# Order of three VectorE products, of two modulation products against a transfer, and of chunk 1's gates, in a two-layer hybrid decoder trunk

## The chip, the cores and the metric

The program runs on one Trainium2 chip, on all 8 cores. Each core computes one sequence of the batch (1 x 2048 tokens, width 1024) through both layers, and no core talks to another. The metric is device time in microseconds (us) of the slowest core.

## What is computed

Each of two layers is a token-mixing sub-layer and a gated convolutional feed-forward sub-layer, both conditioned by a vector c. Cut to what matters here:

```python
mod = silu(c) @ W_ada + b_ada            # shift1, scale1, gate1, shift2, scale2, gate2
h = RMSNorm(x) * (1 + scale1) + shift1
proj = h @ w_in                          # pool | retention q,k,v,g | linear attention q,k,v,a,g
y_pool = causal_multiscale_pool(u_pool)
y_ret  = silu(r_g) * head_rms(chunkwise_retention(rq, rk, rv))
log_alpha = log_sigmoid(g_a @ gla_wa2 + gla_ba) / 16
y_gla  = silu(g_g) * head_rms(chunked_gla(gq, gk, gv, log_alpha)) * gla_norm_g
x += gate1 * (concat(y_pool, y_ret, y_gla) @ w_out)
h = RMSNorm(x) * (1 + scale2) + shift2
a, g = split(causal_depthwise_conv(h @ w_up))
x += gate2 * ((silu(g) * a) @ w_down)
```

## The kernel before

x stays in SBUF for the whole run. The order of work is written out by hand for every engine, and the engines meet at counting semaphores. Nothing reorders it: an instruction that waits holds everything behind it on its engine, DMA issues on POOL and SP included.

**Mixer.** 16 chunks of 128 tokens, in iterations t; iteration t computes attention of chunk t, projects chunk c = t+1 (n counts chunks over both layers), and from t = 2 on multiplies by w_out for the pair of chunks before. Norms are done for pairs of chunks ("duos").

- PE in `pe_iter`: scores (L770), gate logits `p_gl` (L778), first half of w_out (L744), in layer 0 three modulation products (L662), state update (L807), output (L818, L819), projections (L735) around the cumulated gates (`pe_cs`, L751 and L754), second half of w_out, pooling, eight transposes of queries and keys (`pe_tr`, L722, which waits for `v_qkg`), one more projection, six transposes of the output (L895, which wait for `v_y`), the last projection.
- VectorE in `dve_iter`: mask (L1398), w_out's residual (L1390), for every second t the normed input h of the next duo (8 instructions, L1406), state (L1417), rotary (L1421 to L1425), sum of squares (L1428), **y1** = output times 1/rms (L1431, reads PSUM), **qkg** = queries and keys times their cumulated gates (L1435, reads PSUM), **y** = y1 times the silu gate (L1438, reads two tiles in SBUF), w_out's residual again, copies of the transposed queries and keys (L1444, L1446, `v_tr`, for which the next scores wait), copy of the transposed output (L1454).
- POOL (GpSimd) in `pool_iter`: rotary factors (L545), three steps that split the log gates in bf16 parts (L549, L551, L553), state (L563, L565), two copies of the gated keys into `kpad` (L577, which wait for `v_qkg`). Right behind these copies stands, at odd t from 1 to 11, the normalization **n1** of a whole duo (L583, 128x2048), at even t the three sums of squares L590, L592, L594, which wait for ScalarE's square `a_sq`.
- ScalarE in `act_iter`: exp, log, log of the gate logits (L1110 to L1113), exponentials of the cumulated gates (L1123 to L1125), `sqO` (L1128), v (L1131), 1/rms of the heads (L1134, L1136), squares (L1146), silus (L1157, L1173).

Layer 0's first chunk has a prologue of its own, `pe_begin`: projections as the parts of w_in arrive, gates of chunk 0, its transposes.

**Feed-forward.** Two halves of 1024 tokens. In each, 22 steps j of w_up (L945), convolution on ScalarE and VectorE, POOL's product (L614); then 8 output blocks m of w_down (L965), two matmul groups each. Parts of w_down are loaded by `pool_wd` into a ring of three, for block m+3 when block m is done.

**Layer 1's modulation** is made in layer 0's feed-forward without PE: SP loads 48 rows of ada_w (L414, ring of three), POOL multiplies them by silu(c) (`pool_am`, L600), ScalarE sums them (`act_am`, L1245). In the first half products 0 to 18 stand behind steps j of w_up, 19 to 23 behind block m = 5; in the second half 24 to 42 behind the steps, and 43 to 47 in block m = 0, in front of `pool_wd` for block 4.

Of the kernel before, what the change touches and what calls it, by code (L numbers as in the profile page):

```python
# [139 lines left out]
def build(nc):  # L140
# [391 lines left out]
    def pool_h2(e, l, du):  # L532
# [3 lines left out]
        g_h2.up(ins)  # L536

    def pool_iter(e, l, t):
        g = 16 * l + t
        n = g + 1  # L540
        par = (t + 1) % 2
        if 0 <= t + 2 < 16:

            e.wait_ge(v_rb.sem, nn(n))
            g_F.up(e.tensor_tensor(F[:, t % 2], cstab[:, t + 2].unsqueeze(2).broadcast_to([128, 2, 8, 24]),  # L545
                                   fac.unsqueeze(1).unsqueeze(3).broadcast_to([128, 2, 8, 24]), ALU.mult))
        if in_c(t):
            e.wait_ge(a_sph.sem, n + 1); e.wait_ge(a_spb.sem, n + 1)
            g_sp.up(e.tensor_tensor(spb, spb, sp3[:, 0, :, 0:48], ALU.subtract))  # L549
            e.wait_ge(g_sp.sem, 3 * n + 1)  # L550
            g_sp.up(e.tensor_copy(sp3[:, 1, :, 0:48], spb))  # L551
            e.wait_ge(g_sp.sem, 3 * n + 2)
            g_sp.up(e.tensor_tensor(sp3[:, 2, :, 0:48], spb, sp3[:, 1, :, 0:48], ALU.subtract))  # L553
# [12 lines left out]
        if t in (13, 14):  # L566
            pool_h2(e, l, t - 13)
        if t == 15:
            pool_n2(e, l, 3)
        for i in mods(l, t):  # L570
            if i + 3 < QN[l + 1]:
                pool_mod(e, i + 3)
        if in_c(t):
            e.wait_ge(v_rot.sem, n + 1); e.wait_ge(v_qkg.sem, n + 1); e.wait_ge(p_ds.sem, nn(n))

            for a in range(2):
                ins = e.tensor_copy(kpad[:, 4 * a:4 * a + 4, :].rearrange("p (b h) d -> p b (h d)", h=2).rearrange("p b (x d) -> p b x d", d=64)[:, :, 0:4:3, 0:48],  # L577
                                    qkt[:, 8 * a + 4:8 * a + 8, 0:48].rearrange("p (b h) d -> p b h d", h=2))
# [23 lines left out]
    def pool_ffn(e, l):  # L602
        e.wait_ge(p_wo.sem, 32 * (l + 1)); e.wait_ge(v_x.sem, 64 * (l + 1)); e.wait_ge(a_pm.sem, 16 * (l + 1)); e.wait_ge(g_rbf.sem, 16 * (l + 1))
        for hf in range(2):
# [4 lines left out]
            for j in range(NJ):  # L609
                J = 22 * r + j  # L610
                if J + 3 < 44 * (l + 1):
                    pool_wu(e, J + 3)
                e.wait_ge(a_silu.sem, J + 1)
                g_act.up(e.tensor_tensor(actb[:, j, :], Y[:, j % 2, 0, :], Y[:, j % 2, 1, :], ALU.mult))  # L614
                if l == 0 and j < 19:
                    pool_am(e, 24 * hf + j)
# [10 lines left out]
            for m in range(8):  # L627
# [6 lines left out]
                if r == 0 and m == 5:  # L634
                    e.wait_ge(v_n2.sem, 6)
                    for i in range(19, 24):
                        pool_am(e, i)
                if r == 1 and m < 7:
                    for k in ((0, 1), (2,), (3,), (4,), (5,), (6,), (7,))[m]:
                        pool_win(e, 1, k)  # L640
                if r == 1 and m == 0:
                    for i in range(43, 48):
                        pool_am(e, i)
# [43 lines left out]
    def pe_begin(e):  # L687
# [14 lines left out]
        e.wait_ge(a_ga.sem, 1)  # L702
        p_gl.up(e.matmul(ps[6][:, 256:448], gaT[:, 0:128], wa2b, start=True, stop=True))
        e.wait_ge(v_rb.sem, 1)
        pe_proj(e, 1, 256, 640, 5, p_qkr)
        e.wait_ge(d_cbt.sem, 16)
        pe_cs(e, 0, ps[7], 0)
        pe_tr(e, 0)
        e.wait_ge(a_v.sem, 1)
        pe_proj(e, 1, 640, 1024, 2)  # L710
        pe_proj(e, 1, 1792, 2176, 3, p_v)

    def pe_ga(e, du, bank):
# [43 lines left out]
    def pe_iter(e, l, t):  # L757
        g = 16 * l + t
        c = t + 1
# [13 lines left out]
        if in_c(t):  # L773
# [3 lines left out]
            e.wait_ge(v_tr.sem, nn(n))  # L777
            p_gl.up(e.matmul(ps[6][:, 0:192], gaT[:, 128 * (c % 2):128 * (c % 2) + 128], wa2b, start=True, stop=True))  # L778

# [15 lines left out]
        if len(mods(l, t)):  # L795
            e.wait_ge(v_mod.sem, 2)
            e.wait_ge(v_yt.sem, nn(g))
# [30 lines left out]
        if in_c(t):  # L828
# [13 lines left out]
            if g > 0:  # L842
                pe_proj(e, c, 640, 1024, 2)
            pe_cs(e, n, ps[6], 192)
            if g > 0:
# [247 lines left out]
    def act_n2rs(e, l, du):  # L1093
# [4 lines left out]
        a_n2rs.up(e.activation(rstd, lnv, AF.Exp, scale=-0.5))  # L1098

    def act_iter(e, l, t):  # L1100
        g = 16 * l + t
        c = t + 1
        n = 16 * l + c
        if in_c(t):

            e.wait_ge(p_gl.sem, n + 1)
            if t == -1:
                e.wait_ge(v_zero.sem, 1)
            gl = ps[6][:, 256:448] if n == 0 else ps[6][:, 0:192]
            a_e1.up(e.activation(spb, gl.rearrange("p (h d) -> p h d", h=4), AF.Exp, scale=-1.0))  # L1110
            e.wait_ge(a_e1.sem, n + 1)
            a_sph.up(e.activation(sp3[:, 0, :, 0:48], spb, AF.Ln, bias=onec, scale=1.0))
            a_spb.up(e.activation(spb, spb, AF.Ln, bias=onec, scale=1.0))  # L1113
        if 13 <= t < 16:
# [5 lines left out]
        if in_c(t):  # L1120
            e.wait_ge(p_cs.sem, n + 1); e.wait_ge(v_qkg.sem, n); e.wait_ge(g_R.sem, nn(n - 1))
            cs = ps[7][:, 0:194] if n == 0 else ps[6][:, 192:386]
            e.activation(ebn[:, 0:192], cs[:, 0:192], AF.Exp, bias=lnscc, scale=-1.0 / 16.0)  # L1123
# [67 lines left out]
    def act_ffn(e, l):  # L1191
# [5 lines left out]
        for hf in range(2):  # L1197
# [4 lines left out]
            for j in range(NJ):  # L1202
# [181 lines left out]
    def dve_wo(e, l, t, b):  # L1384
# [3 lines left out]
        for i in range(2):  # L1388
            xs = xrows(m0 + i, tk, 256)
            v_x.up(e.scalar_tensor_tensor(xs, ps[4 + b][:, 256 * i:256 * i + 256], modT[:, l, 16 + m0 + i:17 + m0 + i], xs, ALU.mult, ALU.add))  # L1390

    def dve_iter(e, l, t):
        g = 16 * l + t
# [7 lines left out]

        if t == -3 or (t >= 0 and ga_duo(t) is not None):
            du = 0 if t == -3 else ga_duo(t)
            e.wait_ge(g_n1.sem, 8 * l + du + 1); e.wait_ge(p_gg.sem, nn(16 * l + 2 * du - 2)); e.wait_ge(p_ga.sem, nn(8 * l + du - 1))
            for k in range(KC):
                ins = e.tensor_scalar(hT[:, du % 2, k, :], xn[:, k, :], a12[:, l, 0, k:k + 1], modT[:, l, k:k + 1], ALU.mult, ALU.add)  # L1406
            v_h.up(ins)
        if in_t(t):
# [32 lines left out]
        if in_c(t):  # L1441
# [95 lines left out]
```

## Time and profile before

| | us |
|---|---|
| median of 3 runs | 1598.4 (1597.32 to 1650.32) |
| the profiled execution's own time | 1598.23 |
| its span, slowest core (core 4) | 1597.0 |
| spans of the 8 cores | 1583.8 to 1597.0 |
| PE busy | 1470.5 (92%) |
| VectorE busy | 991.5 (62%) |
| ScalarE busy | 822.8 (52%) |
| POOL busy | 811.7 (51%) |

The span lies roughly so, in us from its start: prologue to 87; mixer of layer 0 to 361; its feed-forward to 831, with the second half's w_down from 747 on; mixer of layer 1 to 1119; its feed-forward and the final norm to 1597. "Idle before, and its releaser" says how long an engine stood still ahead of an instruction, and what it waited for last. A line of a timeline may merge several instructions of one source line (x8); its second number is then from the first's start to the last's end. TensorE's granted clock is given as a share of 2.4 GHz.

### The profile page before, as it was taken

The numbers are of one execution on the slowest core, as the hardware profiler recorded it, in microseconds if no ns is written. First come the engines' busy times: TensorE is split into PE (matmuls) and PEld (weight loads), VectorE is DVE, ScalarE is ACT, GpSimd is POOL, SyncE is SP. The second block draws the span as 40 slices with busy tenths as digits, with TensorE's granted clock in tenths as the row PEclk, the third lists the DMA queues.
The fourth block names the chain that finished last, engine by engine and source line by source line (L and its number), as shares of the span: only waits on it lengthen the run. The fifth ranks groups of instructions, "written<-read, shape, count | busy, mean of one in ns | idle before, by whom it ended". The sixth has DMA issues, their size and how long they took to land.

```text
span 1597.0 us, 29592 instructions; the slowest of 8 cores (1583.8 to 1597.0 us)
## 1 busy us (share of the span) xinstructions
PE 1470.5 (92%) x10154; PEld 849.7 (53%) x10239; DVE 991.5 (62%) x1368; ACT 822.8 (52%) x1419; POOL 811.7 (51%) x714
## 2 busy tenths in 40 slices
PE   0479999989999999999897999998999999999998
PEld 0357777764444444444345677776444444444457
DVE  6556776777777327776125677677777632777545
ACT  3365566655666317776116566664554420666432
POOL 3456665565776446776544555556334450334301
PEclk9989999999999999999999999999999999999999
DMA  9973441028767448774781000002644542644362
GB/s 278 187 177 68 77 78 15 2 45 166 155 150 153 81 107 151 150 154 94 134 159 44 2 2 1 2 2 41 103 76 73 79 88 44 109 76 74 48 170 107
DMA packets 40273, 148.60 MB, mean 93 GB/s; under 512 B 5568, under 2 KB 5824, under 8 KB 38208
## 3 DMA queue, kind: packets, MB, share of 16 engines
q0 software_dynamic: 26304, 90.31, 35.2%
q1 hardware_dynamic: 13392, 54.03, 10.5%
q10 hardware_dynamic: 432, 2.36, 0.4%
q8 instruction: 87, 1.43, 0.4%
q14 instruction: 58, 0.48, 0.1%
HBM read 228.58 MB, written 8.39 MB: 148 GB/s over the span
## 4 chain that ended last, share of the span: by engine, by line
PE 73%; DMA 8%; DVE 8%; issue 4%; ACT 4%; POOL 2%; DVEq 0%; ACTq 0%; SPq 0%; POOLq 0%
PE ps L945 35%; PE ps L735 12%; PE ps L965 11%; PE ps L744 5%; PE ps L1024 3%; DMA arena<-w_up 2%; DMA arena<-w_in 2%; DMA arena<-ada_w 2%; DVE arena L1406 1%; PE ps L722 1%; DMA arena<-w_down 1%; DVE arena L1428 1%; PE ps L730 1%; DVE arena L1424 1%; DMA arena<-ada_t 1%
## 5 line engine op out<-in xcount | busy, mean ns | idle before, releaser
L945 PE MATMUL ps<-arena 128*128 128x512 bf16 x2728 | 598.8, 380 | 7.0 <-DMA arena<-w_up 2.7
L945 PEld LDWEIGHTS ps<-arena 128*128 128x128 bf16 x2784 | 272.0, 98 | 333.0 <-issue 5.4
L614 POOL TENSOR_TENSOR arena<-arena 128x1024 bf16<-128x1024 f32 x88 | 207.2, 2354 | 275.2 <-ACT arena L1249 275.2
L1490 DVE SCALAR_TENSOR_TENSOR arena<-ps,arena 128x1023 f32<-128x1023 f32 x176 | 225.7, 1283 | 149.7 <-ACT arena L1241 149.6
L735 PE MATMUL ps<-arena 128*128 128x384 bf16 (+1 forms) x1736 | 297.6, 325 | 1.4 <-ACT arena L1125 1.1
L1491 DVE SCALAR_TENSOR_TENSOR arena<-ps,arena 128x1022 f32<-128x1022 f32 x176 | 225.5, 1281 | 18.4
L735 PEld LDWEIGHTS ps<-arena 128*128 128x128 bf16 x1736 | 166.2, 99 | 89.8 <-issue 8.0
L1241 ACT ACTIVATE arena<-ps,arena 128x1022 f32<-128x1022 f32 (+1 forms) x176 | 212.1, 1205 | 0.2 <-issue 0.2
L965 PE MATMUL ps<-arena 128*128 128x512 bf16 x904 | 201.6, 381 | 6.5 <-DMA arena<-w_down 4.9
L1510 DVE SCALAR_TENSOR_TENSOR arena<-ps,arena 128x512 f32<-128x512 f32 (+2 forms) x80 | 50.7, 642 | 219.2 <-PE ps L965 157.0
L965 PEld LDWEIGHTS ps<-arena 128*128 128x128 bf16 x924 | 90.5, 98 | 114.2 <-issue 8.3
L744 PE MATMUL ps<-arena 128*128 128x256 bf16 x1024 | 123.7, 276 | 9.7 <-ACT arena L1180 6.5
L1240 ACT ACTIVATE arena<-ps,arena 128x1 f32<-128x1 f32 x176 | 52.3, 347 | 145.6 <-PE ps L945 145.6
L600 POOL TENSOR_TENSOR arena<-arena 128x1024 f32<-128x1024 f32 x48 | 112.9, 2360 | 12.9 <-DMA arena<-ada_t 10.3
L744 PEld LDWEIGHTS ps<-arena 128*128 128x128 bf16 x1024 | 100.3, 99 | 26.0 <-issue 10.7
L1249 ACT ACTIVATE arena<-arena 128x1024 f32<-128x1024 f32 x88 | 93.0, 1056 | 13.9 <-DVE arena L1491 13.9
L530 POOL TENSOR_TENSOR arena<-arena 128x2048 f32<-128x2048 f32 x16 | 73.7, 4605 | 24.0 <-DVE arena L1381 15.0
L577 POOL COPY arena<-arena 128x192 bf16<-128x192 bf16 x64 | 34.1, 560 | 99.9 <-DVE arena L1435 99.9
L1237 ACT COPY arena<-ps 128x2 f32<-128x2 f32 x88 | 14.2, 162 | 133.9 <-PE ps L945 133.9
L1390 DVE SCALAR_TENSOR_TENSOR arena<-ps,arena 128x256 f32<-128x256 f32 x128 | 55.4, 476 | 34.8 <-PE ps L744 34.8
L1245 ACT ACTIVATE arena<-arena 128x1024 f32<-128x1024 f32 x48 | 50.7, 1057 | 45.3 <-POOL arena L600 45.3
L1024 PE MATMUL ps<-arena 128*128 128x128 bf16 (+2 forms) x657 | 70.3, 268 | 2.8 <-DMA arena<-w_down 2.5
(189 smaller groups left out, 1895.7 us busy)
## 6 DMA issues: line engine op xcount, KB each, us to landing
arena<-w_up POOLq DMA_DIRECT2D x88, 512.0 KB, 6.5
arena<-ada_t SPq DMA_DIRECT2D x48, 512.0 KB, 4.1
arena<-w_down POOLq DMA_DIRECT2D x32, 704.0 KB, 9.4
arena<-w_in POOLq DMA_DIRECT2D x16, 644.0 KB, 19.2
arena<-ada_w SPq DMA_DIRECT2D x16, 512.0 KB, 15.6
arena<-ada_w POOLq DMA_DIRECT2D x32, 256.0 KB, 6.7
outT<-arena SPq DMA_DIRECT2D x7, 1024.0 KB, 3.9
arena<-xT SPq DMA_DIRECT2D x6, 1024.0 KB, 7.1
```

Of the source, the lines that this page charges most:

```text
L530: g_n2.up(e.tensor_tensor(dst, X[:, du], rstd.unsqueeze(1).broadcast_to([128, KC, 256]), ALU.mult))
L600: g_am.up(e.tensor_tensor(adar[i % 3], adar[i % 3], crow, ALU.mult))
L614: g_act.up(e.tensor_tensor(actb[:, j, :], Y[:, j % 2, 0, :], Y[:, j % 2, 1, :], ALU.mult))
L735: ins = e.matmul(ps[bank][:, 0:c1 - c0], hT[:, c // 2 % 2, k, 128 * (c % 2):128 * (c % 2) + 128], Win[:, k, c0:c1], start=(k == 0), stop=( ...
L744: ins = e.matmul(ps[4 + b][:, 256 * i:256 * i + 256], Wout[:, k, (m0 + i) * 128:(m0 + i + 1) * 128], yT[:, (t - 2) // 2 % 2, k, :], start= ...
L945: ins = e.matmul(pair(u)[:, 512 * tb:512 * tb + 512], wu[:, J % 3, k, 128 * q:128 * q + 128], src[:, k, :], start=(k == 0), stop=(k == KC ...
L965: ins = e.matmul(ps[6 + tb], w[:, j, :], actb[:, j, 512 * tb:512 * tb + 512], start=(j == 0), stop=(j == NJ - 1))
L1024: ins = e.matmul(b[:, 0:w_], w[:, j, :], actb[:, j, c0:c0 + w_], start=(j == 0), stop=(j == NJ - 1))
L1241: a_y.up(e.activation(Y[:, j % 2, q, 2 * hf:1024], pair(u)[:, 2 * hf:1024], AF.Identity, bias=col(("cb", l), ch, 1), scale=c2))
L1249: a_silu.up(e.activation(Y[:, J % 2, 1, :], Y[:, J % 2, 1, :], AF.Silu))
L1490: chain(e, e.scalar_tensor_tensor(Yb[:, 1:1024], P[:, 0:1023], col(("cw", l), 44 + ch, 1), Yb[:, 1:1024], ALU.mult, ALU.add))
L1491: v_conv.up(e.scalar_tensor_tensor(Yb[:, 2:1024], P[:, 0:1022], col(("cw", l), ch, 1), Yb[:, 2:1024], ALU.mult, ALU.add))
```

## The change

1. `dve_iter`: qkg stands ahead of y1, so the order is sum of squares, qkg, y1, y (before: sum of squares, y1, qkg, y).
2. Modulation products: 0 to 21 and 24 to 45 behind the steps of w_up; 22 and 23 in block m = 5; 46 and 47 in block m = 1 of the second half, behind `pool_wd` for block 4 and one part of layer 1's w_in. ScalarE's sums follow.
3. Layer 0, chunk 1: its gate logits are made in the prologue (in bank 7), its gates on ScalarE and POOL in iteration -1, its cumulated gates on PE at the end of the prologue; chunk 0's cumulated gates move from bank 7 to bank 6. Iteration 0 then does none of this. The modulation products of PE wait for the read of bank 7.
4. Both layers: h of duo 1 is made at the end of iteration -1 and no longer in iteration 0 behind the mask.

```diff
+    def pool_gate(e, n):
+        e.wait_ge(a_sph.sem, n + 1); e.wait_ge(a_spb.sem, n + 1)
+        ... the three steps as before
@@ pool_iter
-        if in_c(t):
-            ...
+        if in_c(t) and n != 1:
+            pool_gate(e, n)
@@ pool_iter, behind the kpad copies
             g_kp.up(ins)
+            if n == 0:
+                pool_gate(e, 1)
@@ pool_ffn
-                if l == 0 and j < 19:
+                if l == 0:
                     pool_am(e, 24 * hf + j)
...
-                    for i in range(19, 24):
+                    for i in range(22, 24):
                         pool_am(e, i)
...
-                if r == 1 and m == 0:
-                    for i in range(43, 48):
+                if r == 1 and m == 1:
+                    for i in range(46, 48):
                         pool_am(e, i)
@@ pe_begin
         p_gl.up(e.matmul(ps[6][:, 256:448], gaT[:, 0:128], wa2b, start=True, stop=True))
+        p_gl.up(e.matmul(ps[7][:, 0:192], gaT[:, 128:256], wa2b, start=True, stop=True))
...
-        pe_cs(e, 0, ps[7], 0)
+        pe_cs(e, 0, ps[6], 256)
...
+        e.wait_ge(v_tr.sem, 1)
+        pe_cs(e, 1, ps[6], 192)
@@ pe_iter
         if len(mods(l, t)):
-            e.wait_ge(v_mod.sem, 2)
+            e.wait_ge(v_mod.sem, 2); e.wait_ge(a_e1.sem, 2)
...
-            pe_cs(e, n, ps[6], 192)
+            if n != 1:
+                pe_cs(e, n, ps[6], 192)
@@ act_iter
+        if n == 0:
+            act_gate(e, 1, ps[7][:, 0:192])
...
-                if l == 0 and 1 < j < 21:
+                if l == 0 and j > 1:
                     act_am(e, 24 * hf + j - 2)
@@ dve_iter
-        if t == -3 or (t >= 0 and ga_duo(t) is not None):
+        if t == -3 or (t > 0 and ga_duo(t) is not None):
+            dve_h(e, l, 0 if t == -3 else ga_duo(t))
...
             v_ss.up(e.tensor_reduce(ss, ...))
+        if in_c(t):
+            e.wait_ge(p_qkg.sem, n + 1); e.wait_ge(a_eb.sem, n + 1)
+            v_qkg.up(e.tensor_tensor(qkt[:, 8:16, 0:48], ps[4][:, 0:384]..., ebn..., ALU.mult))
         if in_t(t):
             e.wait_ge(a_rs.sem, g + 1)
             v_y1.up(e.tensor_tensor(sqO..., O01..., rs8..., ALU.mult))
-        if in_c(t):
-            e.wait_ge(p_qkg.sem, n + 1); e.wait_ge(a_eb.sem, n + 1)
-            v_qkg.up(...)
         if in_t(t):
             e.wait_ge(v_y1.sem, g + 1); e.wait_ge(a_sgr.sem, g + 1); e.wait_ge(a_sgg.sem, g + 1); e.wait_ge(p_yt.sem, g)
             v_y.up(e.tensor_tensor(ybuf, sqO, sg[:, t % 2], ALU.mult))
...
+        if t == -1:
+            dve_h(e, l, 1)
```

## Rows read from the trace of the kernel before

**Rows 1.** Waits of PE: engine, line waited for: us in total, times, longest.
```profile
PE ps L722 <- DVE arena L1435: 13.3, 16, 1.8
PE ps L965 <- DMA arena<-w_down: 4.9, 1, 4.9
```
**Rows 2.** Timeline of VectorE, iteration 5 of layer 0: start, us, engine, line, what.
```profile
184.49 0.96 DVE L1431 TENSOR_TENSOR arena<-ps,arena 128x768 f32<-128x768 f32 x1 [0.91 <-ACT arena L1136]
185.36 0.55 DVE L1435 TENSOR_TENSOR arena<-ps,arena 128x384 bf16<-128x384 f32 x1
185.83 0.95 DVE L1438 TENSOR_TENSOR arena<-arena 128x768 bf16<-128x768 f32 x1
```
**Rows 3.** Timeline of POOL, the same iteration.
```profile
186.10 1.17 POOL L577 COPY arena<-arena 128x192 bf16<-128x192 bf16 x2 [4.09 <-DVE arena L1435]
187.24 4.52 POOL L583 TENSOR_TENSOR arena<-arena 128x2048 f32<-128x2048 f32 x1
```
**Rows 4.** Timeline of PE, the same iteration.
```profile
180.78 3.63 PE L735 MATMUL ps<-arena 128*128 128x384 bf16 x24
...
188.07 0.50 PE L895 MATMUL ps<-arena 128*128 128x128 bf16 x6
```
**Rows 5.** Timelines of VectorE and POOL, iteration -1 of layer 1.
```profile
837.37 4.62 DVE L1424 TENSOR_TENSOR arena<-arena 128x192 bf16<-128x192 f32 x1 [0.24 <-DVE arena L1422]
...
842.22 0.56 DVE L1435 TENSOR_TENSOR arena<-ps,arena 128x384 bf16<-128x384 f32 x1
...
837.26 4.51 POOL L557 TENSOR_TENSOR arena<-arena 128x2048 f32<-128x2048 f32 x1
842.97 0.63 POOL L577 COPY arena<-arena 128x192 bf16<-128x192 bf16 x2 [1.20 <-DVE arena L1435]
```
**Rows 6.** Instructions by line: count, duration ns min/median/max; idle before L1438.
```profile
L1424 DVE TENSOR_TENSOR arena<-arena x32: 357/360/4615, 74.2 to 1087.2; 128x192 bf16<-128x192 f32 x32
...
L583 POOL TENSOR_TENSOR arena<-arena x12: 4508/4517/4524, 117.6 to 1042.6; 128x2048 f32<-128x2048 f32 x12
...
  DVE arena L1431: 0.6, 2
```
**Rows 7.** Timelines of VectorE and POOL, layer 0's iterations 13 and 4.
```profile
311.89 2.22 DVE L1424 TENSOR_TENSOR arena<-arena 128x192 bf16<-128x192 f32 x1 [0.24 <-DVE arena L1422]
...
309.37 4.52 POOL L530 TENSOR_TENSOR arena<-arena 128x2048 f32<-128x2048 f32 x1
...
164.64 0.54 DVE L1422 TENSOR_TENSOR arena<-ps,arena 128x384 f32<-128x384 f32 x1
...
164.57 0.83 POOL L563 TENSOR_TENSOR arena<-arena 128x384 f32<-128x384 f32 x1 [2.23 <-DVE arena L1417]
```
**Rows 8.** PE behind a 3.2 us stall; busy time by stretch, granted clock third from right.
```profile
123.77 2.59 PE L744 MATMUL ps<-arena 128*128 128x256 bf16 x14 [3.22 <-ACT arena L1180]
...
124.00:126.00 2.00, 2.00 (x14) 1.50 (x12) 0.00 (x0) 0.28 (x1) 1.30 (x3) 0.60 0.00 0
126.00:128.00 2.00, 2.00 (x40) 1.82 (x39) 1.09 (x3) 0.00 (x0) 0.14 (x1) 0.55 0.04 8
```
**Rows 9.** Timelines in layer 1: VectorE, iteration 0, and PE, iteration 4.
```profile
859.40 0.56 DVE L1435 TENSOR_TENSOR arena<-ps,arena 128x384 bf16<-128x384 f32 x1 [0.82 <-PE ps L735]
...
929.78 0.61 PE L722 MATMUL ps<-arena 128*128 128x128 bf16 x8 [0.68 <-DVE arena L1435]
```
**Rows 10.** Timelines of PE and POOL, w_down of layer 0's second half.
```profile
756.86 28.65 PE L965 MATMUL ps<-arena 128*128 128x512 bf16 x129 [0.57 <-DVE arena L1510]
790.40 11.13 PE L965 MATMUL ps<-arena 128*128 128x512 bf16 x44 [4.89 <-DMA arena<-w_down]
...
781.74 0.59 POOL L499 DMA_DIRECT2D arena<-w_down  x1
```
**Rows 11.** Busy time by stretch, there; last two columns: DMA share and GB/s.
```profile
764.00:770.00 6.00, 6.00 (x29) 2.72 (x28) 0.75 (x1) 3.05 (x6) 4.11 (x2) 1.00 0.98 144
770.00:776.00 6.00, 5.95 (x28) 2.74 (x28) 0.75 (x1) 0.00 (x0) 0.00 (x0) 1.00 1.01 197
```
**Rows 12.** Timeline of PE, iteration 0 of layer 0.
```profile
92.59 3.42 PE L735 MATMUL ps<-arena 128*128 128x256 bf16 x16 [1.05 <-ACT arena L1125]
98.20 0.61 PE L722 MATMUL ps<-arena 128*128 128x128 bf16 x8 [1.76 <-DVE arena L1435]
```

More of the change, by code:

```diff
@@ L536, in pool_h2 @@
         g_h2.up(ins)
+    def pool_gate(e, n):
+        e.wait_ge(a_sph.sem, n + 1); e.wait_ge(a_spb.sem, n + 1)
+        g_sp.up(e.tensor_tensor(spb, spb, sp3[:, 0, :, 0:48], ALU.subtract))
+        e.wait_ge(g_sp.sem, 3 * n + 1)
+        g_sp.up(e.tensor_copy(sp3[:, 1, :, 0:48], spb))
+        e.wait_ge(g_sp.sem, 3 * n + 2)
+        g_sp.up(e.tensor_tensor(sp3[:, 2, :, 0:48], spb, sp3[:, 1, :, 0:48], ALU.subtract))
     def pool_iter(e, l, t):
@@ L546, in pool_iter @@
                                    fac.unsqueeze(1).unsqueeze(3).broadcast_to([128, 2, 8, 24]), ALU.mult))
-        if in_c(t):
[L548 to L553, printed above, removed]
+        if in_c(t) and n != 1:
+            pool_gate(e, n)
         if st_duo(t - 1) is not None and t < 0:
@@ L777, in pe_iter @@
             e.wait_ge(v_tr.sem, nn(n))
-            p_gl.up(e.matmul(ps[6][:, 0:192], gaT[:, 128 * (c % 2):128 * (c % 2) + 128], wa2b, start=True, stop=True))
+            if n != 1:
+                p_gl.up(e.matmul(ps[6][:, 0:192], gaT[:, 128 * (c % 2):128 * (c % 2) + 128], wa2b, start=True, stop=True))
         if 13 <= t < 16:
@@ L843, in pe_iter @@
                 pe_proj(e, c, 640, 1024, 2)
-            pe_cs(e, n, ps[6], 192)
+            if n != 1:
+                pe_cs(e, n, ps[6], 192)
             if g > 0:
@@ L1098, in act_n2rs, with act_gate @@
         a_n2rs.up(e.activation(rstd, lnv, AF.Exp, scale=-0.5))
+    def act_gate(e, n, gl):
+        e.wait_ge(p_gl.sem, n + 1); e.wait_ge(v_zero.sem, 1); e.wait_ge(g_sp.sem, 3 * n)
+        a_e1.up(e.activation(spb, gl.rearrange("p (h d) -> p h d", h=4), AF.Exp, scale=-1.0))
+        e.wait_ge(a_e1.sem, n + 1); e.wait_ge(p_cs.sem, n)
+        a_sph.up(e.activation(sp3[:, 0, :, 0:48], spb, AF.Ln, bias=onec, scale=1.0))
+        a_spb.up(e.activation(spb, spb, AF.Ln, bias=onec, scale=1.0))
     def act_iter(e, l, t):
@@ L1103, in act_iter @@
         n = 16 * l + c
-        if in_c(t):
[L1106 to L1113, printed above, removed]
+        if in_c(t) and n != 1:
+            act_gate(e, n, ps[6][:, 256:448] if n == 0 else ps[6][:, 0:192])
         if 13 <= t < 16:
@@ L1121, in act_iter @@
             e.wait_ge(p_cs.sem, n + 1); e.wait_ge(v_qkg.sem, n); e.wait_ge(g_R.sem, nn(n - 1))
-            cs = ps[7][:, 0:194] if n == 0 else ps[6][:, 192:386]
+            cs = ps[6][:, 256:450] if n == 0 else ps[6][:, 192:386]
             e.activation(ebn[:, 0:192], cs[:, 0:192], AF.Exp, bias=lnscc, scale=-1.0 / 16.0)
@@ L1216, in act_ffn @@
                 if l == 0:
-                    for i in range(19, 24):
+                    for i in range(20, 24):
                         act_am(e, i)
             elif l == 0:
-                for i in range(43, 48):
+                for i in range(44, 48):
                     act_am(e, i)
@@ L1390, in dve_wo, with dve_h @@
             v_x.up(e.scalar_tensor_tensor(xs, ps[4 + b][:, 256 * i:256 * i + 256], modT[:, l, 16 + m0 + i:17 + m0 + i], xs, ALU.mult, ALU.add))
+    def dve_h(e, l, du):
+        e.wait_ge(g_n1.sem, 8 * l + du + 1); e.wait_ge(p_gg.sem, nn(16 * l + 2 * du - 2)); e.wait_ge(p_ga.sem, nn(8 * l + du - 1))
+        for k in range(KC):
+            ins = e.tensor_scalar(hT[:, du % 2, k, :], xn[:, k, :], a12[:, l, 0, k:k + 1], modT[:, l, k:k + 1], ALU.mult, ALU.add)
+        v_h.up(ins)
     def dve_iter(e, l, t):
@@ L1400, in dve_iter @@
             dve_wo(e, l, t, 0)
-        if t == -3 or (t >= 0 and ga_duo(t) is not None):
[L1403 to L1407, printed above, removed]
+        if t == -3 or (t > 0 and ga_duo(t) is not None):
+            dve_h(e, l, 0 if t == -3 else ga_duo(t))
         if in_t(t):
@@ L1428, in dve_iter @@
             v_ss.up(e.tensor_reduce(ss, sqO.rearrange("p (h v) -> p h v", h=8), AX.X, ALU.add))
+        if in_c(t):
+            e.wait_ge(p_qkg.sem, n + 1); e.wait_ge(a_eb.sem, n + 1)
+            v_qkg.up(e.tensor_tensor(qkt[:, 8:16, 0:48], ps[4][:, 0:384].rearrange("p (c d) -> p c d", c=8), ebn.rearrange("p (c d) -> p c d", c=8), ALU.mult))
         if in_t(t):
@@ L1432, in dve_iter @@
                                     rs8.rearrange("p (b h) -> p b h", b=2).unsqueeze(3).broadcast_to([128, 2, 4, 96]), ALU.mult))
-        if in_c(t):
-            e.wait_ge(p_qkg.sem, n + 1); e.wait_ge(a_eb.sem, n + 1)
-            v_qkg.up(e.tensor_tensor(qkt[:, 8:16, 0:48], ps[4][:, 0:384].rearrange("p (c d) -> p c d", c=8), ebn.rearrange("p (c d) -> p c d", c=8), ALU.mult))
         if in_t(t):
```

## The prediction, on record before the changed kernel was run

> **What bounds the kernel now.** The page's first part comes first: PE is busy for 92% of the span, so what counts is PE's idle time and who ends it. The list of waits gives PE's idle time by releaser. Two of its lines are what this change aims at: the eight transposes waited 16 times, 13.3 us in all, for qkg, and the matmuls of w_down waited once, 4.9 us, for a transfer [rows 1]. Next come the timelines of one iteration on three engines. The reader is to see who stands behind whom: in an odd iteration VectorE runs y1, qkg and y in one row without a gap [rows 2]; POOL waits for qkg, makes two copies, and then starts n1, an instruction of 4.5 us [rows 3]; PE waits for y with the output's transposes [rows 4]. y starts 0.27 us before POOL's copies. Nothing in the code makes it so; it comes from y following qkg at once.
>
> **The swap, odd iterations with n1.** POOL and VectorE can block each other. In layer 1's iteration -1, n1 began at 837.26 and ran to 841.77; L1424, a VectorE product of two SBUF tiles, began 0.11 us later and took 4.62 us, to 841.99 [rows 5], where its median is 0.36 [rows 6]. In iteration 13 the same line took 2.22 us, ending 0.2 us after POOL's 4.5 us instruction [rows 7]. A product with one operand in PSUM is not held: L1422 kept its 0.54 us beside POOL's L563, and that its 0.83 [rows 7]. The copies took 0.63 us with VectorE idle [rows 5] and 1.17 us beside y [rows 3]. y has two SBUF operands as L1424 has; y1 and qkg read PSUM.
>
> Now the order qkg, y1, y in iteration 5. PE's projections end at 180.78 + 3.63 = 184.41 [rows 4], so qkg runs from about 184.5 to 185.1 and y1 from 185.0 to 185.9. POOL takes up qkg 0.19 us after its end (842.97 against 842.22 + 0.56) [rows 5], copies for 0.63, and starts n1 at 185.9. y must now wait for y1's end, with three waits more behind it. Directly behind y1 it stood twice before (iteration 15 of each layer, with no qkg), and idled 0.6 / 2 = 0.3 us [rows 6]. So it would start at 186.2, 0.3 us after n1, and ends where n1 lets it: 185.9 + 4.5 + 0.8 = 191.2, instead of 186.78. The order of the two does not hang on the time at which qkg starts: from there, by these rows, n1 is 0.56 + 0.19 + 0.6 = 1.35 us away and y 0.47 + 0.96 + 0.3 = 1.73. PE's transposes of the output, at 188.07 before [rows 4], go at 191.3: 3.3 us later. Late next are VectorE's copies behind y, which release the next scores, so nothing catches up. L583 runs 12 times [rows 6]: 12 x 3.3 = **+39.6**.
>
> The Trainium skill, page "SBUF — State Buffer", section "Who interferes with whom", says that a VectorE instruction with two SBUF inputs and a GpSimd instruction that reads SBUF exclude each other, that whoever issues first keeps the shared pair for the whole instruction, and that one with at most one SBUF input outside the 2-port modes does not take part. By that rule the sum is the one above; by a reading in which y1 too slows POOL's copies, to 1.17, y would be first and the 39.6 would be zero. The trace has no y1 beside such a copy, and the rows on L1424 agree with the rule.
>
> A stall of that length also costs clock. After 3.22 us of idle PE's granted clock was 0.60 and 0.55 in the next two stretches of 2 us [rows 8], that is 0.8 + 0.9 = 1.7 us of full speed lost, at the lower of its two levels, 1.2 GHz. PE will have idled 3.3 to 3.6 us each time. The bounds are 0 and 1.7 each; I take 1.3, nearer to the row of the same length: 12 x 1.3 = **+15.6**.
>
> **The swap elsewhere.** At even iterations POOL's next instruction waits for ScalarE's square, which ends after y has begun, and qkg no longer waits for y1. Of the 13.3 us [rows 1], 0.7 us an iteration in layer 1 [rows 9] and the last iterations of both layers are such waits. I leave out 1.8 (layer 0's iteration 0, below) and some 3.4 that lie in odd or PE-bound iterations; of the 8 left I take 6: **-6**, bounds -8 and -3. In layer 1's iteration 0 qkg waits for PE, to 859.40 [rows 9], and y1 used that wait. There, by ScalarE's timeline, the square is ready, so POOL's 2.1 us sum starts at 860.75, y wants 861.1, and ends at 863.7 where PE wants it at 862.3: **+1.5**.
>
> **w_down ahead of two products.** PE idled 4.89 us until the transfer issued at 781.74 had landed, and then ran 44 matmuls in 11.13 us; 129 took 28.65 before, so 44 take 9.8 [rows 10]. In the new order the issue follows block m = 1, at about 767, behind three transfers of 2.0 MB in all. Between 764 and 776 the DMA moved 144 and 197 GB/s [rows 11], some 170, so 2.8 MB from 765 end near 782, before 756.86 + 28.65 = 785.5 where PE asks. **-6.3** (4.9 and the 1.4 of slower matmuls); if it comes as late as 790, 0. The three products more behind the steps are hidden: POOL idles over 4 us before each of the last two steps, and the small transfers and w_down's first issue go 2.4 us later, ten us before their block.
>
> **Chunk 1 in the prologue.** Today PE waits in iteration 0 for POOL's gates and then, 1.76 us, for qkg; its transposes start at 98.20 [rows 12]. In the new order the gates (3 instructions on ScalarE, 3 on POOL, 2.9 us in all) lie under the projections that PE runs to 87.2, and h under them too. The mask ends 0.6 us later, as h stands ahead of it. PE's projections, at 92.59 today, start when the output's matmuls end, near 90.6; with their 3.4 us [rows 12] qkg is ready at 94.7 and the transposes start at 94.9: **-3.3**, bounds -4.5 and 0. ScalarE's table load and w_out scaling go 1.2 us later there, under PE's work. In layer 1 only h moves: 0.
>
> **Sum.** 39.6 + 15.6 - 6 + 1.5 - 6.3 - 3.3 = +41.1. The profiled execution took 1598.23 (span 1597.0, 1.2 around it), 0.2 under the median: 1598.2 + 41.1 = 1639.3.
>
> **Rivals.**
> 1. n1 holds y, but the clock stays up: 1639.3 - 15.6 = 1623.7. For it: the pause is hardly longer than the one in the rows, which is only one. Against it: that one cost the full 1.7.
> 2. Faster: y gets in before n1, since POOL's copies are slower beside y1 than alone, or POOL takes qkg up later. It decides at 0.4 us between the two starts. Then 1598.2 - 8 - 6.3 - 3.3 = 1580.6. Against it: no PSUM product was seen to slow POOL [rows 7].
> 3. The transfer does not come earlier in effect, since w_in's parts now fill the queue ahead of it: 1639.3 + 6.3 = 1645.6. The DMA's share of 0.98 and 1.01 [rows 11] speaks for it, 3 us of margin against it.
>
> **Chances.** Forecast 0.62; rival 1 0.18; rival 2 0.12; rival 3 0.05; slower still 0.03. The range leaves out rival 2 and the last: 1617 (rival 1 with -8 for the even iterations, and the prologue's -4.5) to 1656 (1.7 us of clock each time, 20.4; -3 for the even iterations; w_down without its clock, -4.9). A measurement of this kernel tells some 2% from no change, 32 us, so the bounds lie at 1566.4 and 1630.4. Rivals 1 and 2 are within 2%, and a tenth of the forecast's own spread: 0.35. Slower by over 2%: 0.64. Faster: 0.01.
>
> **What would show it.** In the new trace L1438's duration should be near 5 us 12 times, each beginning some 0.3 us after an L583; PE's waits should list L895 behind L1438 with some 40 us and L722 behind L1435 near 3; PE's clock should drop in every second iteration. The line of L965 behind w_down should be gone, and the transposes of layer 0's iteration 0 should start near 95. If L1438 stays at 0.95, the forecast is wrong from its largest term on, and rival 2 holds.

## The result, and the profile after

The changed kernel is slower: the ratio of its time to that of the kernel before is 1.030, 95% interval 1.027 to 1.033. The median over its four runs is 1725.75 us (1646.91 to 1826.89), against 1624.36 us (1597.32 to 1729.02) for the kernel before beside it. In some executions, whatever the kernel, the cores of one die show a lower granted clock and take longer (two of these four did, 1826.89 and 1803.54, at 0.85 to 0.88), so that this median says nothing of the change, and the ratios here leave such executions out. The other executions of the changed kernel took 1644.37, 1646.91 and 1647.96; the profiled one is that of 1646.91, and it stands 48.7 us above the profiled run before, 1598.23.

The list of all cores of the changed kernel, where only the last two of the eight and the dies' medians are shown; nothing sets one core apart:

```profile
core 6: 1645.6 us, clock 0.977
core 7: 1638.3 us, clock 0.980
die 0 (median of its cores): 1640.0 us, clock 0.979
die 1 (median of its cores): 1639.6 us, clock 0.979
```

PE's waits in the changed kernel, slowest core (us in total, times, longest us). The line for the output's transposes behind y has grown from 1.7 us to the largest but one; the transposes behind qkg, 13.3 us before [rows 1], are at 3.0; w_down is gone from the front of its block; waits for modulation weights (none on core 4 before, 0.8 us at most on the others) have come in:

```profile
PE ps L905 <- DVE arena L1451: 42.3, 13, 4.3
PE ps L667 <- DMA arena<-ada_w: 5.0, 4, 2.5
PE ps L724 <- DVE arena L1401: 3.0, 6, 0.9
PE ps L730 <- DVE arena L1444: 3.0, 4, 1.1
```

All instructions of y and of n1 (duration min/median/max in ns, first and last start):

```profile
L1451 DVE TENSOR_TENSOR arena<-arena x32: 958/973/4943, 96.5 to 1154.5; 128x768 bf16<-128x768 f32 x32
...
  DVE arena L1447: 9.9, 32
...
  PE ps L905: 42.3, 13
```

```profile
L588 POOL TENSOR_TENSOR arena<-arena x12: 4496/4509/4512, 117.8 to 1087.2; 128x2048 f32<-128x2048 f32 x12
```

y now waits 0.31 us for y1 in every iteration. This is iteration 5 of layer 0, the one of [rows 2] to [rows 4]: VectorE, POOL and PE (start, duration, and in brackets the idle time before).

```profile
196.54 0.56 DVE L1444 TENSOR_TENSOR arena<-ps,arena 128x384 bf16<-128x384 f32 x1 [1.01 <-PE ps L743]
197.01 0.95 DVE L1447 TENSOR_TENSOR arena<-ps,arena 128x768 f32<-128x768 f32 x1
198.27 4.94 DVE L1451 TENSOR_TENSOR arena<-arena 128x768 bf16<-128x768 f32 x1 [0.31 <-DVE arena L1447]
```

```profile
197.29 0.64 POOL L580 COPY arena<-arena 128x192 bf16<-128x192 bf16 x2 [3.11 <-DVE arena L1444]
197.88 4.51 POOL L588 TENSOR_TENSOR arena<-arena 128x2048 f32<-128x2048 f32 x1
```

```profile
199.69 0.49 PE L743 MATMUL ps<-arena 128*128 128x384 bf16 x2
203.46 0.79 PE L905 MATMUL ps<-arena 128*128 128x128 bf16 x6 [3.28 <-DVE arena L1451]
```

n1 starts at 197.88, y at 198.27, 0.39 us too late; the two starts are 0.38 to 0.39 apart in all twelve iterations. n1 keeps its 4.51 us and ends at 202.39; y ends at 203.21, 0.82 after it. PE stands still for 3.28 us. The stretches of 2 us on PE's clock (PE, PEld, DVE, ACT, POOL busy; then PEclk, DMA share, GB/s):

```profile
202.00:204.00 2.00, 0.54 (x6) 0.57 (x7) 2.00 (x4) 0.00 (x0) 1.90 (x2) 0.88 0.00 0
204.00:206.00 2.00, 2.00 (x11) 1.16 (x9) 1.64 (x4) 0.37 (x1) 0.00 (x0) 0.50 0.00 0
206.00:208.00 2.00, 2.00 (x15) 1.39 (x14) 0.42 (x1) 0.86 (x2) 0.00 (x0) 0.77 0.03 8
```

0.50 is the lower level, 1.2 GHz: from 204 on 1.0 + 0.46 us of full speed are lost while PE works. It does not fall each time: on core 6 the clock is at 0.50 to 0.57 from some 2 to 4 us behind nine of the twelve stalls, and at 1.00 behind three (those that end at 317.5, 983.2 and 1092.5). In two of the twelve, iteration 1 of either layer, PE waited 4.30 us instead of 3.28.

Where the time went, from PE's first instruction of each stage, as the mean of cores 4 to 7 of each profile, in us. The same four cores are taken in every kernel below:

| stage | before | after |
|---|---|---|
| the first transposes (in the prologue) to layer 0's first w_up product (mixer 0) | 278.5 | 307.2 |
| to layer 1's first gate product (feed-forward 0) | 466.6 | 460.9 |
| to layer 1's first w_up product (mixer 1) | 287.2 | 312.8 |
| to the last block (feed-forward 1) | 390.2 | 390.6 |
| last block, first to last product | 78.9 | 78.5 |

The two mixer stages take 28.7 and 25.6 us more, feed-forward 0 takes 5.7 less; the other two are as they were. Mixer 0 so holds the prologue's second half. The first transposes themselves come at 81.9 before and 83.3 after; in the other kernels they come between 81.2 and 83.2, with the prologue's edit and without it.

### The profile page after: what moved, and what is told of

Its sections match the earlier page's. It is cut to its first block, busy times and chain, and to the rows that moved or that the text cites. A ratio compares the mean times of both kernels' runs of the same rounds, so it can differ in the third digit from the quotient of the medians.

```text
span 1645.6 us, 29698 instructions; the slowest of 8 cores (1634.3 to 1645.6 us)
## 1 busy us (share of the span) xinstructions
PE 1488.0 (90%) x10154; PEld 856.1 (52%) x10239; DVE 1040.3 (63%) x1368; ACT 823.3 (50%) x1419; POOL 807.6 (49%) x714
## 4 chain that ended last, share of the span: by engine, by line
PE 76%; DVE 9%; DMA 7%; issue 4%; ACT 3%; POOL 1%; DVEq 0%; SPq 0%; ACTq 0%; POOLq 0%
PE ps L955 35%; PE ps L743 13%; PE ps L975 12%; PE ps L752 5%; DVE arena L1451 4%; PE ps L1034 3%; DMA arena<-ada_w 3%; DMA arena<-w_in 2%; DVE arena L1447 1%; DVE arena L1406 1%; PE ps L905 1%; DMA arena<-w_up 1%; PE ps L778 1%; PE ps L738 1%; DVE arena L1392 1%
## 5 line engine op out<-in xcount | busy, mean ns | idle before, releaser
L743 PE MATMUL ps<-arena 128*128 128x384 bf16 (+1 forms) x1736 | 306.5, 331 | 0.3 <-issue 0.3
L1525 DVE SCALAR_TENSOR_TENSOR arena<-ps,arena 128x512 f32<-128x512 f32 (+2 forms) x80 | 50.7, 643 | 212.1 <-PE ps L975 150.3
L1260 ACT ACTIVATE arena<-arena 128x1024 f32<-128x1024 f32 x88 | 93.0, 1056 | 11.7 <-DVE arena L1506 11.7
L1451 DVE TENSOR_TENSOR arena<-arena 128x768 bf16<-128x768 f32 x32 | 78.8, 2461 | 9.9 <-DVE arena L1447 9.9
L540 POOL TENSOR_TENSOR arena<-arena 128x192 f32<-128x192 f32 x32 | 17.9, 559 | 130.2 <-ACT arena L1115 130.2
L1401 DVE SCALAR_TENSOR_TENSOR arena<-ps,arena 128x256 f32<-128x256 f32 x128 | 55.4, 476 | 35.7 <-PE ps L752 35.7
```

Source lines behind the costliest of these rows:

```text
L743: ins = e.matmul(ps[bank][:, 0:c1 - c0], hT[:, c // 2 % 2, k, 128 * (c % 2):128 * (c % 2) + 128], Win[:, k, c0:c1], start=(k == 0), stop=( ...
L1260: a_silu.up(e.activation(Y[:, J % 2, 1, :], Y[:, J % 2, 1, :], AF.Silu))
L1451: v_y.up(e.tensor_tensor(ybuf, sqO, sg[:, t % 2], ALU.mult))
```

## Experiments

**One edit at a time.** e1 takes the swap out of the changed kernel and leaves all else of the change; e2 puts the swap alone into the kernel before. The edit shown is e1's; e2's is the same the other way round.

```diff
-        if in_c(t):
-            e.wait_ge(p_qkg.sem, n + 1); e.wait_ge(a_eb.sem, n + 1)
-            v_qkg.up(e.tensor_tensor(qkt[:, 8:16, 0:48], ps[4][:, 0:384]...
         if in_t(t):
             e.wait_ge(a_rs.sem, g + 1)
             v_y1.up(...)
+        if in_c(t):
+            e.wait_ge(p_qkg.sem, n + 1); e.wait_ge(a_eb.sem, n + 1)
+            v_qkg.up(e.tensor_tensor(qkt[:, 8:16, 0:48], ps[4][:, 0:384]...
```

> The changed kernel with y1 ahead of qkg again; all else of the change kept. If the collision of y with n1 is the whole loss, VectorE's product y takes 0.95 us in all 32 iterations, PE waits for it about 2 us in all, and the time is 1586 to 1592: the profiled kernel before (1598) less the w_down wait (6 to 8 us) and at most 5 of the prologue. Rival: the other two edits cost too (the transfers of modulation weights that PE waits for, 4 to 5 us in the changed kernel's list of waits): 1595 or more.

Measured: median 1592.35 us, ratio 0.996 (0.994 to 0.997). PE's wait for qkg is back, and y is at its old duration:

```profile
PE ps L730 <- DVE arena L1448: 15.5, 16, 2.4
```

```profile
L1451 DVE TENSOR_TENSOR arena<-arena x32: 947/948/1206, 96.2 to 1098.5; 128x768 bf16<-128x768 f32 x32
```

> The kernel before with qkg ahead of y1 and nothing else changed. If the swap carries the loss by itself: y near 4.9 us in 12 iterations, each some 0.3 us behind n1, and about 1598 + 12 x 4.6 = 1653 (3.3 us of stall and 1.3 to 1.7 of clock each, nothing given back at the even iterations). Rival: the loss needs the other edits as well, by which POOL or the prologue runs earlier: 1635 or less.

Measured: median 1653.36, ratio 1.034 (1.032 to 1.036), the expected value. By stages its mixers take 307.2 and 313.9. The line that e1 lacks is here:

```profile
PE ps L895 <- DVE arena L1438: 43.1, 15, 4.3
```

So the whole loss is the swap's: with the other parts around it (after less e1) 30.7 us in mixer 0 and 25.6 in mixer 1, 56.3 in all; by itself (e2 less before) 28.7 and 26.7, 55.4. The rest of the change is a gain of 6.6 us by e1's median beside its own runs of the kernel before (1598.9), and of some 8 by the stages.

**Is it n1?** e3 keeps the changed kernel, swap included, and lets n1 start only behind y. Nothing is taken away; POOL alone waits.

```diff
-            e.wait_ge(a_rstd.sem, du + 1); e.wait_ge(g_sqs.sem, du + 1)
+            e.wait_ge(a_rstd.sem, du + 1); e.wait_ge(g_sqs.sem, du + 1); e.wait_ge(v_y.sem, g + 1)
```

> The changed kernel in which POOL's n1 waits for y of the same iteration; the order qkg, y1, y stays. If what costs is that y stands behind n1, all 12 long y are gone and the time is 1586 to 1593, as without the swap; PE's wait for y falls from 42 us to 2. Rival: the swap costs by delaying y1 and y themselves, whatever POOL does: above 1620.

Measured: median 1589.28, ratio 0.994 (0.992 to 0.996). One wait on POOL takes 58 us off the changed kernel. POOL pays 17.4 us for it, which nobody waits for:

```profile
L1451 DVE TENSOR_TENSOR arena<-arena x32: 957/958/1207, 96.2 to 1096.1; 128x768 bf16<-128x768 f32 x32
...
  POOL arena L588: 17.4, 12
  PE ps L905: 1.9, 4
```

The mixers take 275.1 and 283.8. Against these the changed kernel's cost of the collision is 32.1 + 29.0 = 61.1 us, 5.1 each time. PE's busy and idle time in the two stages divides it: PE idles 40.4 us more in the changed kernel, and is busy 20.8 us longer with the same matmuls, which is the clock. And against e1 (276.5 and 287.2) the swap without collision is worth 1.4 + 3.4 = 4.8.

**How much of it is clock?** e4 is the changed kernel with 16 more matmuls, a projection computed twice over whose results are thrown away, ahead of the wait for y in each odd iteration up to 11. y is as late as before.

```diff
+        if in_t(t) and t % 2 == 1 and t <= 11:
+            for _ in range(2):
+                pe_proj(e, c, 2192, 2576, 3)
```

> The changed kernel with 16 extra matmuls of 384 columns (2.6 us) on PE, in the 12 iterations with n1, ahead of the transposes that wait for y; their results are overwritten. They do no useful work and lie in the stall of 3.3 us. If a part of the loss is the clock, which fell to its lower level after each stall (0.50 in a 2 us stretch, 1.7 us lost), the time falls in spite of the added work, by 12 x 1.3 to 12 x 1.7, to 1627 to 1632. Rival: the lower clock behind the stalls is hidden or comes anyway: 1645 to 1650.

Measured: median 1632.13, ratio 1.021 (1.020 to 1.023). More work, and 15.6 us less time than the changed kernel by the two mixer stages (297.5 and 306.9): 1.3 us each time (9.7 us in mixer 0 and 5.9 in mixer 1). PE's wait for y shrinks to 11.8 us, and the clock stays up through the same pause:

```profile
PE ps L908 <- DVE arena L1454: 11.8, 14, 1.7
```

```profile
198.00:200.00 2.00, 1.29 (x9) 0.61 (x8) 2.00 (x2) 0.00 (x0) 2.00 (x2) 1.00 0.00 0
200.00:202.00 2.00, 1.92 (x17) 1.17 (x18) 1.96 (x6) 0.37 (x1) 0.43 (x1) 1.00 0.00 0
202.00:204.00 2.00, 1.90 (x17) 1.51 (x18) 1.44 (x2) 1.97 (x4) 0.00 (x0) 1.00 0.00 0
```

Rival 1, that the clock stays up by itself, falls with it. The fill gives back less than the 20.8 because it is not free: in iteration 5 its 16 matmuls and the eight behind them run for 4.06 us, so the 16 take some 2.6 and twelve times 16 some 31 (an estimate), and PE still idles 10.4 more than in e3: together some 1 us more than the 40.4 of the bare stalls. PE's busy time is 35.1 above e3's, some 4 more than the fill's own.

**The two small parts.** e5 is the kernel before with only part 2 of the change, the modulation products; e6 has only parts 3 and 4, chunk 1's gates and h of duo 1. Part of e5's edit:

```diff
-                if l == 0 and j < 19:
+                if l == 0:
...
-                    for i in range(19, 24):
+                    for i in range(22, 24):
...
-                if r == 1 and m == 0:
-                    for i in range(43, 48):
+                if r == 1 and m == 1:
+                    for i in range(46, 48):
```

> The kernel before with only the modulation products moved (0 to 21, 24 to 45 behind the steps of w_up, 46 and 47 behind the transfer for block 4). The prediction's own term: 4.9 us of waiting and 1.4 of slower matmuls gone, 1592. The stages of the two traces, read side by side on three cores, say 8 for the whole feed-forward of layer 0, 1590. Rival: the transfer waits in the queue behind w_in's parts and little is gained: 1596 to 1598.

> The kernel before with only chunk 1's gates and h of duo 1 moved forward. In the changed kernel the transposes of iteration 0 came 4.7 us earlier, and then PE waited 4.4 us in iteration 1 for weights of the modulation products. If that wait takes all back: 1597 to 1599, with PE's list naming ada_w at 3 to 5 us. If the wait came from the swap's timing alone, the term of the prediction stands: 1594 to 1595.

Measured: e5 1607.04 median, ratio 0.995 (0.990 to 1.000); e6 1618.45, ratio 0.996 (0.989 to 1.003). Neither ratio settles a part of 6 or of 2 us. The stages say more: e5's only difference of size is feed-forward 0, 460.6 instead of 466.6, **-6.0**, as in every kernel with that part (460.3 to 461.3); e6's is mixer 0, 276.4 instead of 278.5, **-2.1**.

The -6.0 is not all w_down. From the first product of block m = 1 to layer 1's first gate product PE takes 68.2 or 68.3 us on every core of every kernel with part 2. Without it the cores differ: 69.9 to 75.7 before, 74.7 on core 4, from which [rows 10] are, and 72.7 as the mean of cores 4 to 7. The wait itself is 4.9 us on core 4 and 1.5 on core 5. So w_down's part is worth 6.5 on core 4 and 4.5 in the mean; the other 1.5 lie ahead of the block and are no effect of the edit that any run shows: e2 and e6, which do not have it, take 465.5 for the whole stage.

In the changed kernel PE enters w_down's block without waiting for the transfer; the 0.57 us ahead of it are for VectorE:

```profile
785.71 14.62 PE L975 MATMUL ps<-arena 128*128 128x512 bf16 x66 [0.57 <-DVE arena L1525]
```

**Why the prologue gave less.** On the slowest cores the transposes of iteration 0 start 12.3 us after the first transposes in the changed kernel (95.89 against 83.60, core 6) and 17.0 before (98.20 [rows 12] against 81.19, core 4), but the cores differ: as the mean of cores 4 to 7 it is 12.5 against 16.1, 3.6 earlier, and 13.2 in e6, 2.9 earlier by the prologue's edit alone. Then PE waits for modulation weights, on core 6 of the changed kernel three times, 4.4 us in all. As the mean of the four cores such waits in the first 130 us are 0.3 us before, 1.1 in e6, 3.0 in e3 and 4.3 in the changed kernel:

```profile
95.89 0.61 PE L730 MATMUL ps<-arena 128*128 128x128 bf16 x8 [1.52 <-ACT arena L1148]
...
103.03 0.34 PE L667 MATMUL ps<-arena 128*128 128x1 bf16 x8 [2.53 <-DMA arena<-ada_w]
104.26 0.34 PE L667 MATMUL ps<-arena 128*128 128x1 bf16 x8 [0.89 <-DMA arena<-ada_w]
105.55 0.35 PE L667 MATMUL ps<-arena 128*128 128x1 bf16 x8 [0.95 <-DMA arena<-ada_w]
```

They travel beside an x tile of 1 MB: on core 6 SP issues it at 90.74 and POOL the three parts of weights from 93.17 on, and they land 9.7 to 11.1 us after their issue, where it was 6.2 to 7.6 before. e7 is e3 with that x, duo 3's, issued behind the last part of w_out instead of ahead of it.

> The third kernel of the first call (the changed kernel with n1 behind y, 1589) with one transfer moved: SP loads x of duo 3 (1 MB) behind the last part of w_out and no longer between the last two. If PE's wait for the modulation weights in iteration 1 comes from sharing the DMA with this megabyte, the wait of 5.0 us shrinks to 1 or 2 and the time falls by 3 to 4, to 1585 or 1586. Rival: the transfers share it with w_out and late issue anyway: 1588 to 1590.

Measured: 1605.03 median, ratio 0.987 (0.972 to 1.002), too wide to judge by. The weights of core 6 land 4.2 to 5.6 us after their issue, PE's waits for them fall from 3.0 us to 0.1 in the mean of the four cores, and mixer 0 is 273.8 against e3's 275.1. On core 5 PE's timeline from 90 to 108 has no wait for modulation weights, and the next thing that PE stands still for is POOL's gate of another chunk:

```profile
92.73 0.61 PE L732 MATMUL ps<-arena 128*128 128x128 bf16 x8 [1.53 <-ACT arena L1150]
104.38 0.41 PE L761 MATMUL ps<-arena 128*128 128x192 bf16 x3 [1.99 <-POOL arena L546]
```

e10 is the same kernel again, run twelve times instead of six:

> The kernel of e7 again (changed kernel, n1 behind y, the third duo's x behind the last part of w_out on SP's queue), for an interval that e7's noisy run did not give. If the later x is worth what its stage showed (273.8 us against 275.1 up to layer 0's w_up), the ratio is near 0.993, 1587 to 1589; if that was noise, it is e3's 0.994. Either way it is faster than both kernels.

Measured: 1606.36 median beside 1617.72 for the kernel before, ratio 0.993 (0.987 to 0.998); mixer 0 271.9. It is faster than both kernels, as e3 is; than the kernel before by less than 1%. That it is faster than e3 only mixer 0 says, by 1.3 us (e7) and 3.2 (e10). e3 ran on another chip than these two; e1 and e6, which do the same work in mixer 0 on the two chips, are 0.1 apart there.

**Where else can n1 go?** If a product of two SBUF tiles is held by whatever POOL runs, moving n1 only chooses the victim. e8 puts n1 ahead of kpad's copies, with no new wait; e9 does so too and has it wait for the rotary product as well, `e.wait_ge(v_rot.sem, 16 * l + t + 2)`.

```diff
+        if st_duo(t - 1) is not None and t > 0:
+            du = 8 * l + st_duo(t - 1)
+            e.wait_ge(a_rstd.sem, du + 1); e.wait_ge(g_sqs.sem, du + 1)
+            g_n1.up(...)
         if in_c(t):
             e.wait_ge(v_rot.sem, n + 1); e.wait_ge(v_qkg.sem, n + 1); e.wait_ge(p_ds.sem, nn(n))
...
-        if st_duo(t - 1) is not None and t > 0:
-            du = 8 * l + st_duo(t - 1)
-            e.wait_ge(a_rstd.sem, du + 1); e.wait_ge(g_sqs.sem, du + 1)
-            g_n1.up(...)
```

> The changed kernel with POOL's n1 ahead of the two copies into kpad in the same iteration, with no wait added. POOL idles some 4 us there for qkg, so n1 would run from about 182 to 186.5 in the clock of the rows and y, wanted at 186.2, is held 0.3 us at most. If only the overlap with y costs, the time is 1587 to 1592, as with n1 behind y. Rival: copies that come 0.5 to 1 us later hold up the state update or VectorE's products in the same stretch: 1595 or more.

Measured: 1621.78 median, ratio 1.003 (0.997 to 1.009): the expected 1587 to 1592 did not come. y keeps its 0.96 in the median, but the rotary product is held for 4.67 us in six of the twelve iterations on core 5, five of them in layer 1; in the other iterations of layer 0 y starts near n1's end and takes 1.28 to 2.09. From POOL and VectorE on core 5:

```profile
931.31 4.63 POOL L579 TENSOR_TENSOR arena<-arena 128x2048 f32<-128x2048 f32 x1
```

```profile
931.49 4.67 DVE L1438 TENSOR_TENSOR arena<-arena 128x192 bf16<-128x192 f32 x1
936.08 0.94 DVE L1441 TENSOR_REDUCE arena<-arena 128x8 f32<-128x768 f32 x1
```

A product of a quarter of y's size, 0.35 us at the least and 0.66 in the median (e9), takes 4.67. It costs less than y did: mixers 281.1 and 297.0, 6.0 and 13.2 over e3, where the collision with y costs 32.1 and 29.0. On core 5 y's line in PE's waits is 3.9 us, and the largest of the mixer's is one for ScalarE, which was not followed further:

```profile
PE ps L730 <- ACT arena L1148: 14.8, 8, 2.2
```

> The changed kernel with n1 moved ahead of kpad's copies and made to wait for the rotary product of its iteration. In e3's iteration 5 that product ends at 201.4 (core 0), so n1 lies from 201.5 to 206.0: beside qkg and y1, which read PSUM, and over the first 1.5 us of y, which would start at 204.5. Theory (a product with an operand in PSUM is not held, one of two SBUF tiles is held until POOL's instruction ends): the rotary product 0.66 and y1 0.95 as ever, y some 2.4 instead of 0.96, twelve times; PE's output transposes wait about 1.4 more than in e3: 1589.3 + 12 x 1.4 = 1606, a ratio near 1.005, with up to 8 us more if kpad's copies, now behind n1, come late for the scores. Rival (what counts is that n1 runs at all during y1 and y, whatever they read): y1 is stretched too, to over 2 us, and the time is near 1621 as in e8.

Measured: 1610.15 median, ratio 0.999 (0.994 to 1.003); mixers 281.4 and 284.2, 6.3 and 0.4 over e3. The rotary product keeps its median, y1 its 0.95 in all 32, and y is held in part. Not twelve times, as was expected: it takes 2.1 to 2.9 us in four iterations of layer 0, and in the other eight it starts within 0.3 us of n1's end and takes 0.97 to 1.14:

```profile
L1451 DVE TENSOR_TENSOR arena<-arena x32: 957/972/2910, 94.6 to 1093.8; 128x768 bf16<-128x768 f32 x32
...
  PE ps L905: 6.5, 8
```

In iteration 5 (core 5) one sees both, y1 untouched within n1 and y caught by its end:

```profile
182.94 0.95 DVE L1447 TENSOR_TENSOR arena<-ps,arena 128x768 f32<-128x768 f32 x1
184.20 2.62 DVE L1451 TENSOR_TENSOR arena<-arena 128x768 bf16<-128x768 f32 x1 [0.31 <-DVE arena L1447]
```

```profile
180.08 4.56 POOL L579 TENSOR_TENSOR arena<-arena 128x2048 f32<-128x2048 f32 x1
184.54 0.66 POOL L584 COPY arena<-arena 128x192 bf16<-128x192 bf16 x2
185.13 0.85 POOL L553 TENSOR_TENSOR arena<-arena 128x384 f32<-128x384 f32 x1
```

So it is the overlap in time that counts and the operands of VectorE's side, not the order in the program. The Trainium skill, page "SBUF — State Buffer", section "Who interferes with whom", says that the two exclude each other when VectorE reads two SBUF inputs and GpSimd's instruction reads SBUF, and that a VectorE instruction with at most one such input, outside the 2-port modes, takes no part. The changed kernel, e4, e8 and e9 agree: y and the rotary product are held, y1 is not, with the durations above.

## Why the prediction was right or wrong

The forecast was 1639.3 (1617 to 1656). The median over all runs, 1725.75, lies outside the range; the three executions that the ratio rests on, 1644.4 to 1648.0, lie within it, slower by 3%, as the likeliest case had it. The collision was foreseen, with its size and its cause. What failed in the sum are three steps: the term for the clock, 15.6, was too small by about 5 (20.8 by PE's busy time); the even iterations took PE to be free once the transposes no longer wait; and the prologue took no account of the weights that have to arrive by then. The range is not the sum of the terms named for it either: these give 1639.3 - 15.6 - 2 - 1.2 = 1620.5 and 1639.3 + 4.8 + 3 + 1.4 = 1648.5, where 1617 and 1656 stand. Step by step:

- **y held behind n1, 12 x 3.3 = 39.6: right.** Twelve y of up to 4.94 us, PE's wait for them 42.3 against 1.9 in e3: 40.4. The race came out as worked out from 1.35 and 1.73 us: y 0.39 late where 0.3 was said, and rival 2's other ground, copies that y1 slows, is gone: they took 0.64 us beside y1, 0.63 with VectorE idle [rows 5]. The 4.30 us of iteration 1 was not foreseen: twice 1.0 more.
- **Clock, 12 x 1.3 = 15.6 (bounds 0 and 1.7): the mechanism right, the size too small.** Stall and clock together cost 61.1 (after less e3), and 61.1 - 40.4 = 20.7 is 1.7 each in the mean, the upper bound, and the row's own value [rows 8], though on core 6 three stalls of the twelve cost no clock and the others so cost more; PE's busy time says the same, 20.8. That the fill of e4 gives back just 15.6 is no proof of the 1.3: it is the 20.8 less what the fill costs.
- **Even iterations -6, and layer 1's iteration 0 +1.5: the sum came out by luck, neither term did.** The swap without collision measures -4.8 (e3 less e1, all iterations) against -4.5. But in the changed kernel's iteration 0 of layer 1 y was not behind POOL's sum: it started at 882.23, and the sum at 882.54, as ScalarE's square came later than read; that +1.5 is 0. So the even iterations gave less than 6, 4.8 at most. The step that failed is that PE is free once the transposes no longer wait. In layer 1 the next instruction waits instead, a gate product for w_out's residual on VectorE, which stands behind y1 and y whatever their order:

```profile
962.11 0.61 PE L730 MATMUL ps<-arena 128*128 128x128 bf16 x8
962.55 1.46 PE L743 MATMUL ps<-arena 128*128 128x384 bf16 x8
964.28 0.40 PE L724 MATMUL ps<-arena 128*32 128x256 bf16 x8 [0.26 <-DVE arena L1401]
```

- **w_down -6.3: right for the core that it was read from.** There the block is 6.5 us shorter and the wait gone; rival 3 falls. In the mean of cores 4 to 7 it is 4.5, since the other cores waited less; that e5's whole stage shows -6.0 is near the forecast by chance.
- **Prologue -3.3: the place right, the effect wrong.** The transposes came 2.9 us earlier in e6, 3.6 in the changed kernel with the swap, and 2.1 of e6's 2.9 arrived. The step that failed took no account of what has to arrive by then: the matmuls of the modulation, moved forward with the rest, meet weights that come no earlier. What an edit that only advances the work is worth is bounded by the next transfer.
- **Layer 1's h, 0: right**, mixer 1 of e1 and e6 is 287.2 and 287.3, as before.

Sum of what the stages show: 61.1 - 4.8 for the swap, -6.0 for feed-forward 0, -2.1 for mixer 0: 48.2, where the profiled runs are 48.7 apart. (With w_down's 4.5 it is 49.7, where the mean spans of cores 4 to 7 are 50.1 apart, 1639.8 and 1589.7; so the two sums agree to about 1 us and not better.) The forecast was 50.7 - 6.3 - 3.3 = 41.1. The 7.6 between are 5.1 of clock, 0.8 of stall, 1.2 in the prologue, 0.3 in feed-forward 0, -0.3 in the swap's gain, and 0.5 that no run places. Rival 2, y ahead of n1, is what e3 makes by force: 1589.3, where 1580.6 was worked out; 3.2 of the 8.7 are the even iterations (-8 there), 1.2 the prologue, and 0.3 feed-forward 0; the other 4.0 stay open.

## What to carry to other kernels

Before two instructions of one engine change places, look for the instruction that each of them now starts beside on the other engine: here 0.39 us decided between 0.96 and 4.94 us, and nothing in the program said so. Such a race belongs in the program as a wait, on the side that has slack: one wait on POOL's long product took 58 us off the changed kernel, and nothing waits for the product. And an earlier start is worth only the distance to the next thing that comes at its old time, a transfer in the prologue, a residual in the even iterations.

## What was not expected of the hardware

- A repeated, useless batch of 16 matmuls in a stall made the kernel faster by 15.6 us, though fill and idle time together were no shorter than the bare stalls: the granted clock stayed 1.00 where it was 0.50 and 0.77.
- A held instruction may let more than one pass. In the changed kernel y ended 0.82 us after n1, and POOL's next product, which had begun at once behind n1, was the one that took longer. In e9's iteration 5, n1 ended at 184.64, kpad's copies at 185.20 and the next product at 185.98 with its usual 0.85 us, and y ended at 186.82, 0.84 after that: it waited for three POOL instructions. What decides between the two was not tried.

```profile
202.36 1.54 POOL L553 TENSOR_TENSOR arena<-arena 128x384 f32<-128x384 f32 x1
```
